# Attention scores with the low parts of k multiplied over 64 partitions, in pairs on the two halves of the array

## The diff under test

For each quad the four matmuls with `khi` come first, still over 128 partitions. Then come the four with `klo`, now over the 64 partitions that hold the high parts of the head's queries: partitions 0 to 63 for even heads and 64 to 127 for odd heads. The product of k's low part and q's low part is no longer formed. Even heads now accumulate in one PSUM bank and odd heads in the other, and the start flag is set only on the first matmul into each bank. The vector engine reads each head from its new place. The tensor engine's loop over the last two blocks is written out.

```diff
                 for i in range(4):
                     head = 4 * qd + i
-                    acc = bank[B_SC + i // 2][:, 256 * (i % 2) + lo:256 * (i % 2) + 256]
+                    acc = bank[B_SC + i % 2][:, 256 * (i // 2) + lo:256 * (i // 2) + 256]
                     q = qs[:, head // 2, head % 2, :]
                     kg = head // (HEADS // KV)
-                    mm(acc, q, khi[:, kg, keys], start=True, stop=False)
-                    last = mm(acc, q, klo[:, kg, keys], start=False, stop=True)
+                    mm(acc, q, khi[:, kg, keys], start=(i < 2), stop=False, skip_group_check=True)
+                for i in range(4):
+                    head = 4 * qd + i
+                    acc = bank[B_SC + i % 2][:, 256 * (i // 2) + lo:256 * (i // 2) + 256]
+                    half = slice(HD * (i % 2), HD * (i % 2) + HD)
+                    last = mm(acc, qs[half, head // 2, head % 2, :], klo[half, head // (HEADS // KV), keys],
+                              start=False, stop=True, skip_group_check=True)
                 last.then_inc(qk_ready, 1)
...
-            with pe.Fori(2, TB) as n:
-                mixer_block(n, Pass(n, 2, TB), n - 1)
+            for n in range(2, TB):
+                mixer_block(n, n, n - 1)
...
                     i_ = v.tensor_tensor_reduce(
                         out=pr[:, qd % 2, i, lo:2 * P],
-                        in0=bank[B_SC + i // 2][:, 256 * (i % 2) + lo:256 * (i % 2) + 256],
+                        in0=bank[B_SC + i % 2][:, 256 * (i // 2) + lo:256 * (i // 2) + 256],
                         in1=bias[:, head, lo:2 * P], scale=1.0, scalar=sink[:, head:head + 1], op0=ALU.add,
```

## The program it belongs to

```python
HEAD_DIM, N_HEADS, N_KV_HEADS, BLOCK = 64, 16, 2, 128

def sliding_window_attention(q, k, v, sinks, rel_bias):
    # each 128-query block sees the previous and its own key block
    ...
    s = jnp.einsum("bnqkgd,bnskd->bnkgqs", qb, kb).astype(jnp.float32) * (HEAD_DIM ** -0.5)
    ...
    s = jnp.where(mask[:, None, None], s + bias, NEG_INF)
    ...
    p = jax.nn.softmax(jnp.concatenate([s, sink], axis=-1), axis=-1)[..., :-1]
    o = jnp.einsum("bnkgqs,bnskd->bnqkgd", p.astype(vb.dtype), vb)
```

## The kernel as it stood

| | before |
|---|---|
| median of 3 runs | 751.18 us (751.17 to 751.3) |
| profiled execution, own time | 751.2 us |
| profiled execution, span | 749.5 us |
| TensorE matmul (PE) busy | 741.1 us, 99% |
| TensorE weight load (PEld) busy | 650.7 us, 87% |
| VectorE (DVE) busy | 656.3 us, 88% |
| ScalarE (ACT) busy | 430.0 us, 57% |
| GpSimd (POOL) busy | 85.5 us, 11% |
| granted TensorE clock | 0.999 of full |

### Profiler output for the unedited kernel

How to read it: one execution, slowest core, us unless ns; L and a number is a source line. 1 busy time by engine, 2 the same in 40 slices (tenths; PEclk the granted TensorE clock), 3 DMA queues, 4 the chain that set the end, 5 groups by cost and what they waited for, 6 DMA issues and landing times.

```text
span 749.5 us, 10670 instructions
## 1 busy us (share of the span) xinstructions
PE 741.1 (99%) x4198; PEld 650.7 (87%) x4198; DVE 656.3 (88%) x759; ACT 430.0 (57%) x551; POOL 85.5 (11%) x120
## 2 busy tenths in 40 slices
PE   9999999999999999999999999999999999999996
PEld 8899888888888888888888899889988999899985
DVE  5996788989899686989999999998799879986997
ACT  6773555453644557564658776654565455545555
POOL 1520000111122101010100101010101010100102
PEclk9999999999999999999999999999999999999999
DMA  9899313161247987777767747677677767686703
GB/s 319 200 316 321 112 57 113 57 164 61 84 127 236 305 232 196 195 225 193 255 169 177 213 124 208 179 201 193 169 191 202 174 171 219 168 215 180 197 1 113
DMA packets 69443, 135.45 MB, mean 181 GB/s; under 512 B 2636, under 2 KB 18068, under 8 KB 69396
## 3 DMA queue, kind: packets, MB, share of 16 engines
q1 hardware_dynamic: 48848, 85.23, 33.6%
q0 software_dynamic: 20336, 49.30, 30.3%
q10 hardware_dynamic: 212, 0.28, 0.1%
HBM read 128.48 MB, written 6.32 MB: 180 GB/s over the span
## 4 chain that ended last, share of the span: by engine, by line
PE 94%; DVE 4%; ACT 1%; issue 1%; POOL 0%; POOLq 0%; DVEq 0%; ACTq 0%
PE pair L1085 45%; PE pair L1044 22%; PE pair L790 6%; PE pair L792 6%; PE pair L791 6%; PE pair L911 3%; PE pair L837 2%; PE pair L812 1%; PE pair L811 1%; PE pair L821 1%; PE pair L859 1%; DVE h L1788 1%; PE pair L1007 0%; PE pair L995 0%; DVE wgt L1745 0%
## 5 line engine op out<-in xcount | busy, mean ns | idle before, releaser
L1390 ACT ACTIVATE high<-home_raw 128x2048 fp32r<-128x2048 f32 x91 | 174.3, 1916 | 148.4 <-PE pair L1085 102.9
L2014 DVE TENSOR_TENSOR home_lo<-home_raw,high 128x2048 fp32r<-128x2048 f32 x91 | 208.4, 2290 | 34.6 <-ACT high L1390 34.1
L1085 PE MATMUL pair<-high,s_hi_tile 128*128 128x512 f32 x440 | 110.3, 391 | 0.3 <-ACT s_hi_tile L1472 0.3
L1085 PE MATMUL pair<-high,s_lo_tile 128*128 128x512 f32 x440 | 109.9, 390 | 0.0
L1085 PE MATMUL pair<-home_lo,s_hi_tile 128*128 128x512 f32 x440 | 109.5, 389 | 0.0
L1085 PEld LDWEIGHTS pair<-home_lo,s_hi_tile 128*128 128x128 f32 x440 | 82.5, 188 | 17.1
L1085 PEld LDWEIGHTS pair<-high,s_lo_tile 128*128 128x128 f32 x440 | 82.4, 188 | 17.1
L1085 PEld LDWEIGHTS pair<-high,s_hi_tile 128*128 128x128 f32 x440 | 81.8, 188 | 17.7 <-issue 0.7
L790 PE MATMUL pair<-h,wgt 128*128 128x512 f32 x192 | 76.5, 399 | 0.0
L792 PE MATMUL pair<-h,wgt 128*128 128x512 f32 x192 | 75.0, 390 | 0.0
L791 PE MATMUL pair<-h,wgt 128*128 128x512 f32 x192 | 74.9, 390 | 0.0
(11 more groups left out here) (228 smaller groups left out, 1129.5 us busy)
## 6 DMA issues: line engine op xcount, KB each, us to landing
home_raw<-in_w_up SPq DMA_DIRECT2D x16, 1024.0 KB, 5.3
home_raw<-in_w_down SPq DMA_DIRECT2D x16, 1024.0 KB, 5.1
raw<-in_w_in SPq DMA_DIRECT2D x26, 512.0 KB, 4.8
home_raw<-in_w_up POOLq DMA_DIRECT2D x12, 1024.0 KB, 8.2
home_raw<-in_w_down POOLq DMA_DIRECT2D x12, 1024.0 KB, 8.4
home_raw<-in_w_in POOLq DMA_DIRECT2D x7, 1024.0 KB, 8.6
home_raw<-in_w_in SPq DMA_DIRECT2D x7, 1024.0 KB, 7.1
home_raw<-in_w_conv_out SPq DMA_DIRECT2D x4, 1024.0 KB, 5.2
```

The costliest lines, as they stand in the source:

```text
L1085: last = mm(pair[region(s, i)][:, b, :], a_[:, k, b * P:(b + 1) * P], w[:, k, :], start=(fresh and kind == 0 and k == 0), stop=(kind == 2 ...
L1390: a(high[n % 2][:, :], home_raw[home_of(s, name)][:, :], ACT.Copy).then_inc(m_hi, 1)
L2014: v.tensor_tensor(home_lo[home][:, :], home_raw[home][:, :], f32(high[n % 2][:, :]), ALU.subtract).then_inc(m_lo, 1)
```

## Expected

The prediction took the tensor engine to bound the kernel. From 751.2 us it took off 3.8 us for matmuls paired side by side and added 1.9 us for seams, giving 749.3 us, range 747.2 to 754.5.

## On the chip

About level: a run takes 0.27% more time than it did.

The changed kernel takes 753.08 us (median of 11 runs) against 751.18 us before: 1.9 us more, a ratio of 1.0027 with a 95% interval of 1.0017 to 1.0037. The range held the time, the direction was wrong: I forecast a gain of 1.9 us.

What follows compares the result with a forecast made beforehand.

Steps and rivals of the forecast that it cites:

- Side-by-side pairs: Score stage: two half-array matmuls share one step, so a group of four costs two steps, saving 3.8 us in all.
- The fear that the loads of the two halves would go one after the other: Score stage: weight loads of a pair run in turn, and nearly all of the 3.8 us gain is gone.
- Price of a seam: Score stage: each of 32 changes between whole-array and half-array matmuls costs an estimated 0.06 us, 1.9 us in all.
- The rival: Score stage: engine empties at each seam, 0.17 us each, 5.4 us; 752.8 us with pairing, 756.6 without; chance three in ten.
- The written-out loop and the rest: Tensor engine's unrolled loop: worth nothing, no gap to remove; nobody waits for scores earlier or later.

## Review

### Why the prediction had the wrong direction

**Main cause.** The prediction was 749.3 us, a gain of 1.9 us; the kernel took 753.08 us against 751.18, a loss of 1.9 us. A change between matmuls over 128 partitions and matmuls over 64 (a seam) costs about 0.2 us each time. A quad of 256 columns has one seam out and one back, 0.38 us, and its two pairs save only 0.24 us. A kernel with the klo matmuls over all 128 partitions again, everything else as changed, took 751.34 us against 751.24 before and 753.08 for the changed kernel. So the whole loss comes with the 64 partitions. With the same matmuls in an order that has four seams a quad instead of two, the kernel took 759.13 us, 6.05 us more than the changed kernel for 32 more seams: 0.19 us each.

**Side-by-side pairs: right.** The prediction said that two matmuls on different halves share one step, which would save 3.8 us. With all four klo matmuls of a quad on the same half, no pair was possible, and the kernel took 756.80 us, 3.7 us more than changed. In the last quad these four took 0.66 us, in pairs 0.43. The fear that the loads of the two halves would go one after the other, and eat the gain, did not come true: in the trace of the changed kernel the two loads of a pair take 0.19 us together, as long as one load over 128 partitions. The Trainium skill, "TensorE: Matmul & The Clock Gate", Part 3, says that small matmuls placed on different tiles of the array run concurrently. The trace agrees for these two halves, with 0.43 us for four matmuls in pairs against 0.66 us without.

**Price of a seam: wrong, the step that failed.** The prediction took 0.06 us a seam, 1.9 us for 32. It had this from another kind of change, transposes back to matmuls, where one step was 0.09 us too long, and gave no reason for going below the 0.09 us; even with it the seams would have come to 2.9 us and the forecast would still have been a gain. Measured, the 32 seams cost some 5.6 us: the 1.9 us lost and the 3.7 us that the pairs gave back, 0.18 us each. The last quad of the changed kernel, with 0.12 us as the usual step of 256 columns and 0.23 us of 512, reads:

| | measured | without a seam | extra |
|---|---|---|---|
| khi, first to klo's first (224.86 to 225.42) | 0.56 | 0.48 | 0.08 |
| klo, two pairs to the strip's first (225.42 to 225.85) | 0.43 | 0.24 | 0.19 |
| strip, first to second (225.85 to 226.19) | 0.34 | 0.23 | 0.11 |

Together 0.38 us for two seams. Of each seam, the first matmul behind it starts some 0.1 us late, and the one behind that some 0.1 us late again. In the trace before, a load starts a whole step ahead of its matmul (203.81 for 203.93); at a seam it starts with it (205.43 for 205.43), and the row of that first matmul lasts 0.50 us where 0.40 is usual. So the second 0.1 us is probably the first matmul waiting for its own load; no run changes the load alone, so this stays an inference. Less the 0.24 us that the pairs save, that is 0.14 us a quad. The quads themselves show it: 1.56 us against 1.41 with whole-array matmuls, 0.15 us more.

**The sum, redone.** A quad of the first block, with 128 columns, lost less: before, from its first score matmul to the strip's second, it took 1.13 us (98.31 to 99.44), after, 1.20 us (98.59 to 99.79). Three quads that are followed by transposes lost 0.10 us (one went from 1.62 to 1.72 us), and nine 0.15 us. That makes 4 x 0.07 + 3 x 0.10 + 9 x 0.15 = 1.9 us; the medians differ by 1.9 us, the stage in the two traces by 1.73 us, as the stretches between the quads took some 0.1 us less.

**The rival had the right price.** The prediction named an engine that empties at each seam as the strongest way to a slower kernel. At 0.17 us each, with pairs, that came to 752.8 us, close to the 753.08 us measured, but it held only three chances in ten. The overlap that it would lose stood in the rows of the trace before, 0.40 us a matmul at a distance of 0.23 us, while the 0.06 us had no row of such a seam behind it. The Trainium skill, "TensorEngine Tiling (Array Packing)", Key Properties, says that a change of the tiling mode drains TensorE. The late starts and the lost lead of the load agree with this, but the rows do not show a full emptying: in one quad the first klo matmul starts at 205.00, while the last khi one ends at 205.06 (204.43 and 0.63), and such ends are modelled. Whether the array truly empties, or only the load is held back, no run here tells apart.

**The written-out loop and the rest: right.** They were said to be worth nothing. With loop, order and banks as changed and all matmuls over 128 partitions, the ratio to before was 1.0002 (0.9993 to 1.0012). After the score stage both kernels need the same 521 us to the end of the span.

### What to carry to other kernels

Price a half-array matmul with its neighbours: here going out and back cost 0.38 to 0.40 us and each pair of 256 columns gave back 0.12 us, so two pairs between the seams lose and four win; three, worth 0.36 us by this sum, were not run. With two pairs the kernel lost 1.9 us, with four (and the queries' low parts left out of the scores) it took 749.61 us against 751.24, and with one pair between seams it lost 7.9 us. On an engine that never idles, compare the distances between starts ahead of and behind the changed instructions too: here half of the cost, 0.19 of 0.38 us, stood in the steps of matmuls that still ran over 128 partitions (khi 0.08 us, strip 0.11 us), and busy time (742.2 against 741.1 us) hardly showed it.

### What the runs showed that I had not expected

A seam costs twice: the first matmul is late by about 0.1 us and the second by about 0.1 us again, 0.19 us in all by the kernel with doubled seams. The price did not depend on whether pairs stand between the seams: with no pair at all khi took 0.57 us (0.56 with pairs) and the step behind the strip's first matmul 0.33 us (0.34 with pairs). It hardly depended on how many half-array matmuls stand there: 0.38 us out and back around two pairs, 0.40 us around four (1.33 us against 1.41 us, with 0.48 us given back by the pairs).

It did depend on the columns. With doubled seams, a quad of 256 columns took 0.39 us more for its two more seams, and a quad of the first block, with 128 columns, 0.29 us (1.71 against 1.42 us), 0.15 us a seam instead of 0.20. Less the 0.23 us that its two pairs give back, this fits the 0.07 us that a quad of the first block lost.
